# RMS norm before a projection: transpose the raw residual token tile by token tile, and apply the factor per token to the products

**Profile.** One profiled execution on the slowest core, in us unless ns is written; L12 is line 12 of the kernel. 1 busy time (PEld: TensorE's weight loads), 2 busy tenths in 40 slices (PEclk: granted clock), 3 DMA queues, 4 the chain that ended last, 5 costly groups with the idle time before them and its releaser, 6 DMA issues.

```text
span 1713.2 us, 25554 instructions
## 1 busy us (share of the span) xinstructions
PE 1556.7 (91%) x10316; PEld 1064.7 (62%) x10321; DVE 564.0 (33%) x1267; ACT 384.9 (22%) x793; POOL 103.9 (6%) x124
## 2 busy tenths in 40 slices
PE   6998899998995999997899999999788699999968
PEld 3554777775663877775678888788653454444433
DVE  2233222222333222222376556765631211111131
ACT  3222211112223211112222333223310111111010
POOL 1000000000000000000301221212100000000000
PEclk9999999999997999997999999999899699999989
DMA  8352344444414344435221122211204599999950
GB/s 226 98 146 87 123 147 148 158 159 119 120 32 147 112 158 147 147 98 172 74 76 29 49 75 75 75 35 67 99 1 133 200 334 348 342 345 347 344 206 24
DMA packets 213185, 249.46 MB, mean 146 GB/s; under 512 B 17579, under 2 KB 190243, under 8 KB 213107
## 3 DMA queue, kind: packets, MB, share of 16 engines
q1 hardware_dynamic: 211696, 245.92, 45.0%
q0 software_dynamic: 720, 2.11, 0.4%
q10 hardware_dynamic: 690, 0.28, 0.1%
HBM read 247.18 MB, written 1.11 MB: 145 GB/s over the span
## 4 chain that ended last, share of the span: by engine, by line
PE 86%; DVE 6%; ACT 5%; issue 2%; POOL 1%; ACTq 0%; DMA 0%; POOLq 0%; DVEq 0%
PE wb L848 18%; PE acc L865 9%; PE wb L940 7%; PE wb L1199 7%; PE wb L748 5%; PE wb L1185 4%; PE wb L945 4%; PE acc L824 3%; PE acc L1226 3%; PE wb L1217 3%; PE acc L1141 3%; PE acc L1041 2%; PE acc L1046 2%; PE acc L1033 2%; PE acc L1268 2%
## 5 line engine op out<-in xcount | busy, mean ns | idle before, releaser
L848 PE MATMUL wb<-hT,W 128*128 128x256 f32 x1408 | 307.2, 379 | 0.0
L848 PEld LDWEIGHTS wb<-hT,W 128*128 128x128 f32 x1408 | 267.5, 190 | 44.2 <-issue 8.6
L865 PE MATMUL acc<-W,work 128*128 128x512 f32 x352 | 154.8, 593 | 2.1 <-DVE work L1708 2.1
L1696 DVE SCALAR_TENSOR_TENSOR work<-wb,cols,work 128x255 f32<-128x255 f32 x88 | 42.5, 483 | 268.0 <-ACT work L1363 261.3
L940 PE MATMUL wb<-hT,W 128*128 128x256 f32 x512 | 121.6, 391 | 0.0
L865 PEld LDWEIGHTS acc<-W,work 128*128 128x128 f32 x352 | 66.7, 190 | 78.4 <-issue 77.4
L1199 PE MATMUL wb<-W,work 128*64 128x512 f32 x512 | 113.4, 595 | 1.0 <-DVE work L2002 1.0
L940 PEld LDWEIGHTS wb<-hT,W 128*128 128x128 f32 x512 | 97.0, 195 | 13.8
L1363 ACT ACTIVATE work<-wb,cols 128x256 f32<-128x256 f32 x88 | 44.9, 560 | 220.3 <-PE wb L848 220.2
L748 PE MATMUL wb<-W,hT 128*128 128x384 f32 x256 | 87.7, 492 | 1.0 <-DVE hT L1625 1.0
L1199 PEld LDWEIGHTS wb<-W,work 128*64 128x64 f32 x512 | 35.4, 137 | 76.5 <-issue 76.5
(11 more groups left out here) (313 smaller groups left out, 1938.9 us busy)
## 6 DMA issues: line engine op xcount, KB each, us to landing
W<-in_w_up_dram SPq DMA_DIRECT2D x44, 1024.0 KB, 7.7
W<-in_moe_w_gate_dram SPq DMA_DIRECT2D x32, 1024.0 KB, 12.5
W<-in_moe_w_up_dram SPq DMA_DIRECT2D x32, 1024.0 KB, 12.9
W<-in_w_down_dram SPq DMA_DIRECT2D x22, 1024.0 KB, 5.0
W<-in_gdn_w_in_dram SPq DMA_DIRECT2D x16, 1024.0 KB, 9.4
wide<-in_moe_w_down_dram SPq DMA_DIRECT2D x16, 1024.0 KB, 9.7
work<-in_moe_w_down_dram SPq DMA_DIRECT2D x16, 1024.0 KB, 11.3
W<-in_w_qkv_a_dram SPq DMA_DIRECT2D x24, 512.0 KB, 6.4
```

Source lines behind the costliest of these rows:

```text
L848: ins = pe.matmul(wb[:, bank, half * T:(half + 1) * T], w[:, kt, f * P:(f + 1) * P], hT[:, kt, :], start=kt == 0, stop=kt == KT - 1)
L865: ins = pe.matmul(all_acc[2 * t + n], aT[:, s, f, t * P:(t + 1) * P], w_down(s)[:, f, n * 512:(n + 1) * 512], start=False, stop=False, ski ...
```

**Old kernel.**

| what | value |
|---|---|
| median of 3 runs | 1717.06 us (1714.4 to 1718.24) |
| the profiled execution, its own time | 1715.4 us |
| its span | 1713.2 us |
| TensorE matmul (PE) busy | 1556.7 us, 91% |
| VectorE (DVE) busy | 564.0 us, 33% |
| ScalarE (ACT) busy | 384.9 us, 22% |
| chain that ended last, by engine | PE 86%, DVE 6%, ACT 5%, issue 2% |
| mean granted TensorE clock | 0.961 |
| waits of PE for the normalised tile (L720 on L1317) | 17.0 us in 4 waits |

**Reference program.**

```python
def rmsnorm(x, g):
    xf = x.astype(jnp.float32)
    y = xf * lax.rsqrt(jnp.mean(xf * xf, axis=-1, keepdims=True) + EPS)
    return (y * g.astype(jnp.float32)).astype(x.dtype)

# first_block, cut
for l in range(DEPTH):                      # 2
    h = rmsnorm(x, attn_norm[l])
    if l == 0:
        q, k, v = jnp.split(h @ w_qkv_a[l], 3, axis=-1)
    else:
        k, v = jnp.split(rmsnorm(x, kv_norm) @ w_kv_b, 2, axis=-1)
        q = h @ w_q_b[0]
    ...                                     # rope on parts of q and k, attention
    x = x + o @ w_o
    x = x + conv_ffn(rmsnorm(x, ffn_norm[l]), w_up[l], conv_w[l], conv_b[l], w_down[l])

def conv_ffn(h, w_up, conv_w, conv_b, w_down):
    u = h @ w_up                            # 1024 -> 2 x 2816
    up = jnp.pad(u, ((0, 0), (CONV_W - 1, 0), (0, 0)))
    u = conv_b + sum(conv_w[j] * up[:, j:j + S_] for j in range(CONV_W))
    gate, val = jnp.split(u, 2, axis=-1)
    return (jax.nn.silu(gate) * val) @ w_down
```

**Modification.** TensorE transposes `xres` itself, all of token tile 0 and then all of token tile 1, each as soon as its addition is done. The copy out of PSUM still applies the norm's weight, on VectorE now as one instruction of 512 columns for each bank. TensorE waits for `hT` bank by bank in the first projection. The sum of squares and `rstd` are made behind the transposes. In attention, ScalarE's copy to `st` applies `rstd` as a scale per partition, in one instruction for each token tile. In a feed-forward layer, where tokens lie along the row, `rstd` is put on a diagonal, a matmul with ones turns it into a row held on all partitions (`rbc`), and VectorE multiplies each product by it into `us`, from which ScalarE and VectorE then take the convolution. The clearing of `acc` moves behind the first projection in the feed-forward layers.

```diff
             def transpose_norm(c):
-                pe.wait_ge(s_xn, 2 * (c + 1))
-                for b in range(4):
-                    for j in range(2):
-                        for t in range(TT):
+                for t in range(TT):
+                    if c:
+                        pe.wait_ge(s_xres, 2 * (c - 1) + t + 1)
+                    for b in range(4):
+                        for j in range(2):
                             ins = pe.transpose(wb[:, b, (2 * j + t) * P:(2 * j + t + 1) * P],
-                                               xn[:, t, (2 * b + j) * P:(2 * b + j + 1) * P], ident)
-                    ins.then_inc(s_trn, 1)
+                                               xres[:, t, (2 * b + j) * P:(2 * b + j + 1) * P], ident)
+                        if t:
+                            ins.then_inc(s_trn, 1)
...
+            def hT_ready(c, k):
+                dve, act = HT_BEFORE[c]
+                if k in (0, 4):
+                    pe.wait_ge(s_hT, dve + HT_GAINS[c] + (1 if k else 0))
+                if k in (2, 6):
+                    pe.wait_ge(s_hTa, act + (1 if k == 2 else 2))
...
+            def rstd_row(n):            # TensorE
+                pe.wait_ge(s_rdiag, n + 1)
+                pe.matmul(wb[:, 3, 0:T], ones, rdiag.rearrange("p t c -> p (t c)"), start=True, stop=True)\
+                    .then_inc(s_rrow, 1)
...
                         ins.then_inc(g.up, 1)
+                        if first and f == 0:
+                            rstd_row(k)
...
                 if k < 2:
-                    pe.wait_ge(s_hT, 4 * (c + 1) + (4 if c > 1 else 0))
-                    pe.wait_ge(s_hTa, 4 * (c + 1) + (4 if c > 1 else 0))
+                    up(0, 0, first=True)
                     clear_acc(c)
-                    up(0, 0)
+                    pe.wait_ge(s_rbc, k + 1)
...
+            def norm(c, gains):         # ScalarE
+                act.wait_ge(s_const, 16)
+                act.activation(root_of_eps[:], const("eps"), ACT.Sqrt)
+                square(c, 0)
+                evac_norm(c, gains)
+                square(c, 1)
+                root(c)
+
+            def rstd_row(n):
+                act.wait_ge(s_rrow, n + 1)
+                act.activation(rbc, wb[:, 3, 0:T], ACT.Copy).then_inc(s_rbc, 1)
...
                     act.wait_ge(g.proj, g.before["proj"] + i + 1)
-                    act.activation(st[:, s, :, 0:width], wb[:, 0:2, 0:width], ACT.Copy).then_inc(g.copied, 1)
+                    for t in range(TT):
+                        ins = act.activation(st[:, s, t, 0:width], wb[:, t, 0:width], ACT.Copy,
+                                             scale=rstd[:, t:t + 1])
+                    ins.then_inc(g.copied, 1)
...
+            def rstd_row(c, n):         # VectorE
+                dve.wait_ge(s_rstd, c + 1)
+                for t in range(TT):
+                    ins = dve.tensor_scalar(rdiag[:, t, :], ident, rstd[:, t:t + 1], None, ALU.mult)
+                ins.then_inc(s_rdiag, 1)
+                dve.wait_ge(s_rbc, n + 1)
...
                     dve.wait_ge(s_trn, 4 * c + b + 1)
-                    for k in (2 * b, 2 * b + 1):
-                        for dst, base in gains:
-                            dve.tensor_scalar(dst[:, k, :], wb[:, b, k % 2 * T:(k % 2 + 1) * T],
-                                              cols[:, 0, base + k:base + k + 1], None, ALU.mult).then_inc(s_hT, 1)
+                    for dst, base in gains:
+                        dve.tensor_tensor(dst[:, 2 * b:2 * b + 2, :],
+                                          wb[:, b, :].rearrange("p (k c) -> p k c", k=2),
+                                          bcast(cols[:, 0, base + 2 * b:base + 2 * b + 2], 2, T), ALU.mult)\
+                            .then_inc(s_hT, 1)
...
                     for f in range(2):
+                        dve.wait_ge(g.up, g.before["up"] + 2 * i + f + 1)
+                        dve.tensor_tensor(us[:, f], wb[:, 2 * s + f, :].rearrange("p (h c) -> p h c", h=2),
+                                          bcast(rbc, 1, 2), ALU.mult).then_inc(g.scaled, 1)
                         dve.wait_ge(g.first, g.before["first"] + 4 * i + 2 * f + 2)
                         for half in range(2):
                             col = 2 * i + f + half * FT
-                            u = wb[:, 2 * s + f, half * T:(half + 1) * T]
+                            u = us[:, f, half, :]
```

More of the change, by code:

```diff
@@ L234, in build @@
         cb = work.take(2, T)
+        us = work.take(2, 2, T)
+        rbc = work.take(T)
+        rdiag = work.take(TT, P)
         work.again()
@@ L331, in build @@
         s_sum, s_ms, s_root, s_rstd = sem("squares_summed"), sem("mean_square"), sem("root"), sem("rstd_ready")
-        s_xn, s_trn, s_hT = sem("xn_ready"), sem("xn_transposed"), sem("hT_ready")
+        s_trn, s_hT = sem("x_transposed"), sem("hT_ready")
+        s_rdiag, s_rrow, s_rbc = sem("rstd_diagonal"), sem("rstd_row"), sem("rstd_row_ready")
         s_hTa = sem("hT_ready_act")
@@ L396, in build @@
         for name, n in (("ffn0", FT // 2), ("ffn1", FT // 2), ("moe", EXPERTS)):
-            counts = {"up": 2, "first": 4, "conv": 2, "silu": 2, "act": 2, "used": 1}
+            counts = {"up": 2, "scaled": 2, "first": 4, "conv": 2, "silu": 2, "act": 2, "used": 1}
             ffn.append(Stage(name, n, 2, 2 if name == "moe" else 1, counts, ffn[-1] if ffn else None))
@@ L401, in build @@
             g.up = sem("ffn_up") if first else ffn[0].up
+            g.scaled = sem("ffn_scaled") if first else ffn[0].scaled
             g.first = sem("ffn_first") if first else ffn[0].first
@@ L496, in _ @@
                 sp.dma_start(pos_i[:], a["positions"].rearrange("a (t p) -> p (a t)", p=P)).then_inc(s_pos, 16)
-            early = where["ones"][0]
+            early = where["le"][0]
             sp.dma_start(cst[:, 0:early], consts[:, 0:early]).then_inc(s_const, 16)
@@ L715, in transpose_norm, with hT_all @@
                     pe.wait_ge(s_cols, 1)
-                pe.wait_ge(s_xn, 2 * (c + 1))
-                for b in range(4):
-                    for j in range(2):
-                        for t in range(TT):
-                            ins = pe.transpose(wb[:, b, (2 * j + t) * P:(2 * j + t + 1) * P],
-                                               xn[:, t, (2 * b + j) * P:(2 * b + j + 1) * P], ident)
-                    ins.then_inc(s_trn, 1)
+                    pe.wait_ge(s_x, 16)
+                for t in range(TT):
[3 more added lines that the diff above has]
+                        for j in range(2):
+                            ins = pe.transpose(wb[:, b, (2 * j + t) * P:(2 * j + t + 1) * P],
+                                               xres[:, t, (2 * b + j) * P:(2 * b + j + 1) * P], ident)
[7 more added lines that the diff above has]
+                    pe.wait_ge(s_hTa, act + (1 if k == 2 else 2))
+            def hT_all(c):
+                dve, act = HT_BEFORE[c]
+                pe.wait_ge(s_hT, dve + 2 * HT_GAINS[c])
+                pe.wait_ge(s_hTa, act + 2 * HT_GAINS[c])
+            def rstd_row(n):
+                pe.wait_ge(s_rdiag, n + 1)
+                pe.matmul(wb[:, 3, 0:T], ones, rdiag.rearrange("p t c -> p (t c)"), start=True, stop=True)\
+                    .then_inc(s_rrow, 1)
             def clear_acc(c):
@@ L735, in heads, with proj @@
                 kcol, vcol = g.pairs * P, g.pairs * P + P
-                def proj(i, s, q):
+                def proj(i, s, q, first=False):
                     t, half = q // 2, q % 2
@@ L746, in proj @@
                         tok = slice(t * P, (t + 1) * P)
+                        if first and t == 0:
+                            hT_ready(c, k)
                         if l == 0:
@@ L753, in proj @@
                     if l == 1 and half == 1:
+                        if first and t == 0:
+                            hT_all(c)
                         for k in range(KT):
@@ L829, in body @@
                     ins.then_inc(g.used, 1)
-                pe.wait_ge(s_hT, 4 * (c + 1) + (4 if l else 0))
-                pe.wait_ge(s_hTa, 4 * (c + 1) + (4 if l else 0))
                 for q in range(4):
-                    proj(0, 0, q)
+                    proj(0, 0, q, first=True)
                 clear_acc(c)
@@ L839, in feed, with up @@
                 g = ffn[k]
-                def up(i, s):
+                def up(i, s, first=False):
                     g.front_loaded(pe, i, s)
@@ L847, in up @@
                             for kt in range(KT):
+                                if first and f == half == 0:
+                                    hT_ready(c, kt)
                                 ins = pe.matmul(wb[:, bank, half * T:(half + 1) * T],
@@ L892, in hT_plain @@
             def hT_plain(c):
-                pe.wait_ge(s_hT, 20 + 2 * (c + 1))
-                pe.wait_ge(s_hTa, 20 + 2 * (c + 1))
+                pe.wait_ge(s_hT, 10 + 2 * (c + 1))
+                pe.wait_ge(s_hTa, 10 + 2 * (c + 1))
```

(69 more changed lines are left out.)

**Predicted.** TensorE was taken to bound the kernel, idle at four seams behind a serial chain. Savings of 9.6 + 2.3 + 1.5 - 0.6 = 12.8 us gave a forecast of 1704.5 us, between 1699 and 1711.5.

**Effect.** New time over old: 0.9924, so faster.

The changed kernel takes 1703.27 us in the median of 4 runs (1701.22 to 1705.48), against 1715.96 us for the kernel before in its 4 runs: a ratio of 0.9924, with a 95% interval from 0.9910 to 0.9939, which is 10 to 15 us less. The profiled execution took 1705.48 us, 9.94 us less than the 1715.4 us of the one before.

What follows compares the result with a forecast made beforehand.

Steps and rivals of the forecast that it cites:

- Each feed-forward seam saves about 4.8 us: At the two feed-forward seams: first product 6.0 us earlier, less an estimated 1.2 us; about 4.8 us each, 9.6 for two.
- the price of the transposes: At the feed-forward seams: transposes of tile 0 directly follow the last product; those of tile 1 end after 3.6 us in all.
- The clearing and the row matmul give back 1.2 us: Feed-forward seams: clearing acc behind the first projection, plus a matmul and perhaps a short wait, costs an estimated 1.2 us together.
- At the start the weights leave at most 2.3 us: Kernel start: first weights seen at 17.48, first product ran at 19.73, so at most 2.3 us are won.
- Of the seam ahead of the second attention layer about 1.5 us remain: Ahead of the second attention layer: seam held by late weights, so of 5.5 us only about 1.5 us are gained.
- The copy to st as two instructions costs 0.3 us: First step of each attention layer: the split copy adds about 0.3 us where exposed, 0.6 us in the sum.
- The multiplication of the feed-forward products is hidden: Feed-forward steps: an estimated 0.7 us twice in each of 22 steps, hidden on VectorE, which idles 268.0 us before the taps.
- The way to the other side: Feed-forward steps: longer chain from product to SiLU joins TensorE's path, 0.8 us in 22 steps, time about 1722 us; slower 0.03.
- the forecast sum of 12.8 us: Whole kernel: total saving from feed-forward seams, start and second attention layer, less the st copies: 9.6 + 2.3 + 1.5 - 0.6.

**Why the prediction was right in its sum, and which steps of it missed.**

The main cause of the 12.7 us by which the median fell (1715.96 to 1703.27 us) is that TensorE no longer stands behind the chain of second addition, square, root and normalising pass at the two feed-forward seams (the stretches between an attention layer and the feed-forward layer behind it). From the second addition to the first product it was 9.72 and 9.61 us and is 2.66 us; 1.37 us come back behind it, as the clearing of acc (the PSUM banks in which a layer sums its output) and the matmul for the row of factors now stand between products. Net 5.69 and 5.58 us, 11.3 of the 11.6 us that the profiled execution had gained when it reached the final norm.

The runs split the 6.95 us at the seam near 546 us (9.61 less 2.66). The kernel before there, from the second addition to the first product:

```profile
546.24 1.22 DVE L1635 TENSOR_TENSOR xres<-acc,xres 128x1024 f32<-128x1024 f32 x1 [2.21 <-PE acc L824]
550.52 3.49 PE L720 MATMUL wb<-cst,wide 128*128 128x128 f32 x16 [4.32 <-ACT wide L1317]
555.20 0.81 PE L731 MATMUL acc<-zeros 128*128 128x512 bf16 x3 [1.19 <-issue]
555.85 4.48 PE L848 MATMUL wb<-hT,W 128*128 128x256 f32 x20
```

With the changed kernel made to wait for rstd before its transposes, the first product came at 5.35 us: not waiting is worth 2.69 us. With the changed kernel made to wait for all of hT, it came at 3.75: waiting bank by bank is worth 1.09 us. The kernel before with products of zeros in its idle time ran its 16 transposes at a granted clock of 1.00 in 1.97 us, where the kernel before itself ran them at 0.53 in 3.49 us, and came to its first product in 8.09 us: the clock is worth 1.52 us. The rest, 9.61 - 5.35 - 1.52 = 2.74 us, is what stays out even when rstd is awaited. By the timelines it is the normalising pass (the start of the transposes moves from 4.28 to 3.10 us, 1.18 us), and the wait for the last copy to hT with the clearing ahead of the first product (1.84 us from the last transpose to the first product before, 0.28 us with rstd awaited bank by bank, 1.56 us). The 1.09 us of the wait bank by bank are taken to be a part of this last term; neither the normalising pass nor the clearing was tried alone.

Point by point:

- "Each feed-forward seam saves about 4.8 us": 5.69 and 5.58 measured. The step that missed is the price of the transposes. The prediction took 3.6 us from the row of the kernel before, where they ran at half clock because TensorE had idled ahead of them. Behind products they take 1.04 and 1.09 us, 2.57 us with the wait for the second tile between (168.66 to 171.23).
- "The clearing and the row matmul give back 1.2 us": 1.37 us.
- "At the start the weights leave at most 2.3 us": 2.23 us. The first product now waits 1.18 us for the weights.
- "Of the seam ahead of the second attention layer about 1.5 us remain": wrong in sign. The weights do hold the first product, and it comes 0.94 us earlier (8.68 instead of 9.62 us behind the second addition). But the step left out that TensorE now idles 6.31 us ahead of it. The first 16 products take 6.04 us at a clock of 0.50 and 0.71 instead of 3.69 at 1.00. The layer with its seam takes 138.38 us where it took 136.52, a loss of 1.86 us. Of that the slow projection is 2.37 us and the rest of the layer 0.43 us, less the 0.94. With the idle time filled by products of zeros the 16 products took 3.72 us, so their slowness is the clock, shown. That the loss can be had back is not shown: in that run the weights landed 1.27 us later and the layer was only 0.53 us shorter. The seam was also not held by weights before the change, as the step had it: there TensorE waited 1.71 us for ScalarE's last copy.
- "The copy to st as two instructions costs 0.3 us": the copy in the second attention layer went from 0.92 to 1.16 us, about 0.24 us where exposed.
- "The multiplication of the feed-forward products is hidden": right. It takes 692 ns, VectorE is busy 6.11 instead of 4.71 us a step, and the step is 20.68 us in both kernels; from the first down-projection to the end of its layer each of the two layers takes 201.17 us, where it took 201.18 and 201.17.
- The way to the other side, 0.8 us in each of 22 steps, did not occur: the step did not move.

So the gain at the two feed-forward seams was forecast 1.7 us too small (9.6 for 11.27), and the second attention layer, forecast as a gain of 1.5 us less a copy of 0.3, lost 1.86, which is 3.1 us too high. The misses went opposite ways, and that the forecast sum of 12.8 us came out close to the 12.7 us between the medians is in part luck (from the 1717.06 us that the prediction started from, it is 13.8 us). Between the two profiled executions it is 11.6 us up to the final norm and 9.9 us in the whole span; the unchanged layers behind it took 1.7 us longer in the one after, within the 4.3 us by which the changed kernel's own runs differ. In the six profiled executions they took from 921.5 to 930.1 us.

The Trainium skill, in "TensorE: Matmul & The Clock Gate", Part 1, says that activity releases a throttle and that an idle TensorE falls back to 1.2 GHz. The trace of the second attention layer agrees: 0.50 behind 6.31 us without a matmul, 1.00 with products of zeros in their place. The section "HAM oscillation — how this bites in real kernels" on the same page of the Trainium skill describes a matmul group made to start cold by a wait for DMA. This seam is such a case: TensorE's work ended sooner, its wait grew from 1.71 to 6.31 us, and the products behind it started at 0.50.

The weights of this seam come slowly for their size. The rates in the kernel before, from 401 to 420 us in 40 equal slices:

```profile
GB/s 0 0 0 0 0 0 0 0 0 0 0 0 0 0 0 0 0 0 0 0 78 103 384 369 388 373 323 319 281 236 217 219 217 218 302 259 405 414 414 414
```

By the order of issue, 369 to 388 GB/s is `w_q_b`, in rows of 256 floats, and 217 to 236 GB/s is `w_kv_b`, in rows of 64 floats (256 bytes). The Trainium skill, in "DMA: Bandwidth & Descriptors", Specifications, asks for at least 512 bytes for the full rate. The trace goes with it; no run here laid those rows out otherwise.

**What to carry to other kernels.**

A factor per token can be taken out of the way of a transpose and a projection and applied to the products; it pays where the engine that multiplies has idle time (166 us here) and the matmul engine waits for the factor. Price the seam from both sides: what TensorE's own work costs once it no longer idles (3.6 us became 2.1), and what the next thing it waits for is, for if that is a weight transfer, ending sooner mostly makes the wait longer (6.31 us for 1.71 here, and the first product only 0.94 us earlier), and the products behind it can start at half clock.

**What the runs showed of the hardware.**

- The same idle time does not always bring the same clock. With the changed kernel waiting for rstd, three waits of 3.10 to 3.17 us without a matmul in one execution were followed by transposes at 0.72, 0.55 and 1.00. When the changed kernel awaited all four transposed banks, two waits of 1.37 us were followed by 32 products in 8.83 us (0.81) and in 7.14 us. Of the two feed-forward seams the one near 171 us was the dearer both times. What sets the clock apart there was not tried.
- Filling the idle time with products of zeros held the clock at 1.00 in each of four places (three in the kernel before, one in the changed kernel).
- The first projection of the whole kernel took 10.53 to 10.60 us in three profiled executions (of the kernel before, the one after, and the one that waits for rstd) and 12.32, 12.65 and 12.71 us in the other three, at first with its products about twice as far apart, though the granted clock stands as 1.00 in their records too. Its cause stays open. The layers that the change leaves alone, behind the fourth addition, took 921.5 to 930.1 us in the six. Differences of a few us between single executions therefore say nothing of a change; the seams had to be compared each from its own start.
